# Feed-forward groups computed with features on the partitions

### What does this kernel compute?

```python
# first block, once
h = rms_norm(x, norm_ffn_pre[l])
f = (jax.nn.silu(h @ w_ffn_gate[l]) * (h @ w_ffn_up[l])) @ w_ffn_down[l]
x = x + rms_norm(f, norm_ffn_post[l])
...
def swiglu(h, w_gu, w_down):
    g, u = jnp.split(h @ w_gu, 2, axis=-1)      # D_FF_2 = 2816 columns each
    return (jax.nn.silu(g) * u) @ w_down
...
# second block: two rounds of
x = x + 0.5 * swiglu(rmsnorm(x, ffn1_norm[l]), ffn1_w_gu[l], ffn1_w_down[l])
...                                             # the mixer of the round
x = x + 0.5 * swiglu(rmsnorm(x, ffn2_norm[l]), ffn2_w_gu[l], ffn2_w_down[l])
```

### What was edited?

The gate and up columns are interleaved by 256 in place of 512, which makes eleven groups of 512 columns (256 gate, 256 up) in a layer. Groups 0 and 1 are computed as before and turned. Groups 2 to 10 take 128 weight columns as the stationary operand: the high part of the weights meets the high and low activations in one matmul of 512 columns (AT0 now holds both beside each other), the low part meets the high activations in one of 256. The two halves of a bank are then added: ScalarE copies the right half out, VectorE adds the left. As tokens now lie along the row, the norm's factor is spread over the partitions once in a layer (RSF) and multiplied into the gate by VectorE; the up half's factor is left to the output of the down product (RSH). The result needs no turn. These groups use four PSUM banks each, 0 to 3 and 4 to 7 by turns.

```diff
-        AT0 = sb("AT0h", [128, 8, S], F32R), sb("AT0l", [128, 8, S], F32R)
+        AT0B = sb("AT0", [128, 2, 8, S], F32R)
+        AT0 = AT0B[:, 0], AT0B[:, 1]
...
+            RSF = sb("RSF", [128, S], F32, c1)
...
-        PB = [ctx.enter_context(nc.psum_tensor(f"PB{i}", [128, 512], F32)) for i in range(8)]
+        PX = ctx.enter_context(nc.psum_tensor("PX", [128, 8, 512], F32))
+        PB = [PX[:, i, :] for i in range(8)]
...
-            gate, upper = [], []
-            for g in range(5):
-                gate.append(product(wgu, 1024 * g, 512, AT0, P, blocks=4 if by_blocks and g == 0 else 0))
-                upper.append(product(wgu, 1024 * g + 512, 512, AT0, Q, lead=LEAD if by_blocks and g == 0 else 0))
-            gate.append(product(wgu, 5120, 512, AT0, P))
+            groups = [product(wgu, 0, 512, AT0, P, blocks=4 if by_blocks else 0),
+                      product(wgu, 512, 512, AT0, Q, lead=LEAD if by_blocks else 0)]
+            for g in range(2, NG):
+                groups.append(product(wgu, 512 * g, 512, AT0, (0, 1, 2, 3) if g % 2 else (4, 5, 6, 7), features=True,
+                                      wide=True))
             down = [product(wd, 512 * c, 512, FT, (Q, P)[c], (0, 22), blocks=blocks_out if c else 0) for c in range(2)]
-            return gate, upper, down
+            return groups, down
...
-            bank = p.banks[b // 2 if p.features else b]
+            bank = p.banks[b // 2 if p.features and not p.wide else b]
...
-                if p.features:
+                if p.wide:
+                    f = slice(j + b * 128, j + b * 128 + 128)
+                    e.matmul(PB[bank].rearrange("p (h s) -> p h s", h=2), h[:, f], AT0B[:, :, kx, :], start=start,
+                             stop=False, skip_group_check=True)
+                    ins = e.matmul(PB[bank][:, 0:S], l[:, f], p.src[0][:, kx, :], start=False, stop=stop,
+                                   skip_group_check=True)
+                elif p.features:
                     start = start and b % 2 == 0
...
+            eps = D * EPS
+            if n == "f1":
+                e.wait_ge(*on("rs", ("f0", "half")))
+                eps = RSH["f0"][:, b:b + 1]
+            e.scalar_tensor_tensor(sb_, ss[:, b:b + 1], eps, ss[:, 2 + b:3 + b], ALU.add, ALU.add).then_inc(*up("dve"))
             e.wait_ge(*last("dve"))
...
             root(e, SP[n], RS[n], TM[n], 2, D ** 0.5, "rs", n)
+            if n == "f0":
+                e.tensor_scalar(RSH[n], SP[n], EPS, None, ALU.mult).then_inc(*up("rs", (n, "half")))
+            elif n in RSH:
+                e.wait_ge(*on("rs", n))
+                e.tensor_scalar(RSH[n], RS[n], 0.5, None, ALU.mult).then_inc(*up("rs", (n, "half")))
 
...
         def act_silu(e, f, g, b):
+
             p = F[f][0][g]
             e.wait_ge(*on("mm", p.end(b)))
             if g == 0:
                 e.wait_ge(*on("rs", f"f{f}"))
-            if g >= 2:
-                e.wait_ge(*on("hT", (f, g - 2)))
-            e.activation(silu_out(f, g, b), PB[p.banks[b]][:, 0:512 if g < 5 else 256], ACT.Silu,
+            e.activation(SR[:, 2 * g + b, 0:256], PB[p.banks[b]][:, 0:256], ACT.Silu,
                          scale=RS[f"f{f}"][:, b:b + 1]).then_inc(*up("f_silu", (f, g, b)))
 
         def dve_mult(e, f, g, b):
-            sl = silu_out(f, g, b)
-            if g < 5:
-                e.wait_ge(*on("mm", F[f][1][g].end(b)))
+            s = SR[:, 2 * g + b, 0:256]
             e.wait_ge(*on("f_silu", (f, g, b)))
-            e.scalar_tensor_tensor(sl, upper_out(f, g, b), RS[f"f{f}"][:, b:b + 1], sl, ALU.mult,
-                                   ALU.mult).then_inc(*up("f_mult", (f, g, b)))
-
-        def h_parts(f, g):
-            return 2 if g < 5 else 1
+            e.tensor_tensor(s, PB[F[f][0][g].banks[b]][:, 256:512], s, ALU.mult).then_inc(*up("f_mult", (f, g, b)))
 
         def pe_turn_h(e, f, g):
             e.wait_ge(*on("f_mult", (f, g, 1)))
-            for q in range(h_parts(f, g)):
-                bank = 4 + 2 * (g % 2) + q
-                if g >= 2:
-                    e.wait_ge(*on("f_lo", (f, g - 2, q)))
-                else:
-                    for s, key in H_FREE[f].get(bank, ()):
-                        e.wait_ge(*on(s, key))
-                key = (f, g) if q == h_parts(f, g) - 1 else (f, g, q)
-                turned(e, bank, [SR[:, 2 * (g % 2) + b, t * 128:t * 128 + 128] for t in (2 * q, 2 * q + 1)
-                                 for b in range(2)], "hT", key)
-
-        def act_h_hi(e, f, g, q):
-            t = 4 * g + 2 * q
-            e.wait_ge(*on("hT", (f, g) if q == h_parts(f, g) - 1 else (f, g, q)))
-            e.activation(FT[0][:, t:t + 2, :].rearrange("p t s -> p (t s)"), PB[4 + 2 * (g % 2) + q][:, :],
-                         ACT.Copy).then_inc(*up("f_hi", (f, g, q)))
-
-        def dve_h_lo(e, f, g, q):
-            t = 4 * g + 2 * q
-            e.wait_ge(*on("f_hi", (f, g, q)))
-            e.tensor_tensor(FT[1][:, t:t + 2, :].rearrange("p t s -> p (t s)"), PB[4 + 2 * (g % 2) + q][:, :],
-                            FT[0][:, t:t + 2, :].rearrange("p t s -> p (t s)").bitcast(F32),
-                            ALU.subtract).then_inc(*up("f_lo", (f, g, q)))
+            turned(e, F[f][0][g].banks[0], [SR[:, 2 * g + b, t * 128:t * 128 + 128] for t in range(2) for b in range(2)],
+                   "hT", (f, g))
+
+        def pe_spread(e, f):
+
+            n = f"f{f}"
+            e.wait_ge(*on("rs", n))
+            e.wait_ge(*on("f_mult", (f, 0, 1)))
+            turned(e, F[f][0][0].banks[1], [RS[n][:, b:b + 1].broadcast_to([128, 128]) for b in range(2)], "rsP", n)
+
+        def act_spread(e, f):
+            e.wait_ge(*on("rsP", f"f{f}"))
+            e.activation(RSF[:, :], PB[F[f][0][0].banks[1]][:, 0:S], ACT.Copy).then_inc(*up("rsb", f"f{f}"))
+
+        def group_rooms(f, g):
+
+            b0 = F[f][0][g].banks[0]
+            rooms = [SR[:, 2 * (g % 2) + i, :].rearrange("p (t s) -> p t s", t=2) for i in range(2)]
+            sums = [[PX[:, b0 + 2 * i:b0 + 2 * i + 2, S * j:S * j + S] for j in range(2)] for i in range(2)]
+            return rooms, sums
+
+        def act_right(e, f, g, i):
+
+            rooms, sums = group_rooms(f, g)
+            if g < 4:
+                e.wait_ge(*on("hT", (f, g - 2)))
+            else:
+                e.wait_ge(*on("f_lo" if i else "f_mult", (f, g - 2)))
+            e.wait_ge(*on("mm", F[f][0][g].end(2 * i + 1)))
+            e.activation(rooms[i], sums[i][1], ACT.Copy).then_inc(*up("f_right", (f, g, i)))
+
+        def dve_gate(e, f, g):
+            (x, _), (sums, _) = group_rooms(f, g)
+            e.wait_ge(*on("f_right", (f, g, 0)))
+            e.tensor_tensor(x, sums[0], x, ALU.add).then_inc(*up("f_gate", (f, g)))
+            if g == 2:
+                e.wait_ge(*on("rsb", f"f{f}"))
+            e.wait_ge(*on("f_gate", (f, g)))
+            e.tensor_tensor(x, x, RSF[:, :].unsqueeze(1).broadcast_to([128, 2, S]), ALU.mult).then_inc(*up("f_rs", (f, g)))
+
+        def act_silus(e, f, g):
+            (x, _), _ = group_rooms(f, g)
+            e.wait_ge(*on("f_rs", (f, g)))
+            e.activation(x, x, ACT.Silu).then_inc(*up("f_silu", (f, g)))
+
+        def dve_up(e, f, g):
+            (_, u), (_, sums) = group_rooms(f, g)
+            e.wait_ge(*on("f_right", (f, g, 1)))
+            e.tensor_tensor(u, sums[0], u, ALU.add).then_inc(*up("f_up", (f, g)))
+
+        def dve_mults(e, f, g):
+            (x, u), _ = group_rooms(f, g)
+            e.wait_ge(*on("f_silu", (f, g)))
+            e.wait_ge(*on("f_up", (f, g)))
+            e.tensor_tensor(u, u, x, ALU.mult).then_inc(*up("f_mult", (f, g)))
+
+        def turned_h(f, g):
+
+            if g < 2:
+                return PB[F[f][0][g].banks[0]].rearrange("p (t s) -> p t s", t=2)
+            return group_rooms(f, g)[0][1]
+
+        def act_h_hi(e, f, g):
+            e.wait_ge(*on("hT" if g < 2 else "f_mult", (f, g)))
+            e.activation(FT[0][:, 2 * g:2 * g + 2, :], turned_h(f, g), ACT.Copy).then_inc(*up("f_hi", (f, g)))
+
+        def dve_h_lo(e, f, g):
+            e.wait_ge(*on("f_hi", (f, g)))
+            e.tensor_tensor(FT[1][:, 2 * g:2 * g + 2, :], turned_h(f, g), FT[0][:, 2 * g:2 * g + 2, :].bitcast(F32),
+                            ALU.subtract).then_inc(*up("f_lo", (f, g)))
 
         def dve_down(e, f, c, b):
-            n = f"n{f}"
-            p, x = F[f][2][c], X[:, b, c * 512:c * 512 + 512]
+            p, x, n = F[f][1][c], X[:, b, c * 512:c * 512 + 512], f"f{f}"
             e.wait_ge(*on("mm", p.end(b)))
-            e.scalar_tensor_tensor(x, PB[p.banks[b]][:, :], 0.5, x, ALU.mult,
+            if c == b == 0:
+                e.wait_ge(*on("rs", (n, "half")))
+            e.scalar_tensor_tensor(x, PB[p.banks[b]][:, :], RSH[n][:, b:b + 1], x, ALU.mult,
                                    ALU.add).then_inc(*up("xadd", (NEXT[f], c, b)))
 
         NEXT = {1: "ev", 2: "f3", 3: "od", 4: "out"}
```

(242 more changed lines are left out.)

1 line of the change is left out of this document (removed).

### Where does the old version spend its time?

The page is one execution under the profiler, slowest core; times in us unless marked ns, Lnnn a source line. Parts: engine busy times, 40 slices in busy tenths (PEclk is TensorE's granted clock), DMA queues, the critical chain, the costliest instruction groups (busy, mean ns, idle before and its releaser), DMA issues.

```text
span 1410.9 us, 18057 instructions
## 1 busy us (share of the span) xinstructions
PE 1388.5 (98%) x6740; PEld 1158.0 (82%) x6740; DVE 885.4 (63%) x1327; ACT 771.7 (55%) x1164; POOL 53.5 (4%) x62
## 2 busy tenths in 40 slices
PE   8999999999999999999999999999999999999999
PEld 7898788788887888888788888888888877888887
DVE  6999856665545655556977555555555594665543
ACT  6679944554545544445866454445444576554441
POOL 2021000000000000000000000000000070000000
PEclk9999999999999999999999999999999999999999
DMA  8544456476665566566346665566655540376651
GB/s 309 176 122 134 152 162 182 133 224 180 192 185 173 176 186 189 182 187 200 111 159 199 190 184 188 185 189 183 189 181 191 158 141 28 120 217 186 190 183 60
DMA packets 127206, 242.55 MB, mean 172 GB/s; under 512 B 7568, under 2 KB 13328, under 8 KB 127120
## 3 DMA queue, kind: packets, MB, share of 16 engines
q1 hardware_dynamic: 126208, 239.15, 55.3%
q0 software_dynamic: 624, 2.10, 0.4%
q10 hardware_dynamic: 288, 0.14, 0.0%
HBM read 240.31 MB, written 1.05 MB: 171 GB/s over the span
## 4 chain that ended last, share of the span: by engine, by line
PE 93%; DVE 4%; ACT 2%; issue 1%; DMA 0%; SPq 0%; ACTq 0%; DVEq 0%
PE PB L347 27%; PE PB L349 27%; PE PB L348 27%; PE PB L393 5%; PE PB L638 2%; PE PB L527 1%; DVE WL L320 1%; PE PB L341 1%; PE PB L343 1%; PE PB L342 1%; ACT WH L314 1%; PE PB L531 0%; DMA X<-in_x_dram 0%; PE PB L1041 0%; PE PB L851 0%
## 5 line engine op out<-in xcount | busy, mean ns | idle before, releaser
L320 DVE TENSOR_TENSOR WL<-RAW,WH 128x1024 fp32r<-128x1024 f32 (+2 forms) x454 | 554.0, 1227 | 438.5 <-ACT WH L314 436.9
L314 ACT ACTIVATE WH<-RAW 128x1024 fp32r<-128x1024 f32 (+2 forms) x454 | 476.2, 1053 | 506.0 <-PE PB L349 494.7
L347 PE MATMUL PB<-WH,AT0h 128*128 128x512 f32 (+3 forms) x1248 | 493.2, 395 | 6.0 <-DVE AT0l L1287 6.0
L349 PE MATMUL PB<-WH,AT0l 128*128 128x512 f32 (+3 forms) x1248 | 482.7, 387 | 0.0
L348 PE MATMUL PB<-WL,AT0h 128*128 128x512 f32 (+3 forms) x1248 | 482.2, 386 | 0.0
L347 PEld LDWEIGHTS PB<-WH,AT0h 128*128 128x128 f32 x1248 | 235.5, 189 | 53.0 <-issue 8.6
L349 PEld LDWEIGHTS PB<-WH,AT0l 128*128 128x128 f32 x1248 | 235.3, 189 | 47.5
L348 PEld LDWEIGHTS PB<-WL,AT0h 128*128 128x128 f32 x1248 | 235.5, 189 | 46.2 <-issue 2.2
L347 PE MATMUL PB<-WH,FTh 128*128 128x512 f32 x440 | 171.9, 391 | 0.0
L349 PE MATMUL PB<-WH,FTl 128*128 128x512 f32 x440 | 171.3, 389 | 0.0
L348 PE MATMUL PB<-WL,FTh 128*128 128x512 f32 x440 | 171.2, 389 | 0.0
(11 more groups left out here) (315 smaller groups left out, 1081.3 us busy)
## 6 DMA issues: line engine op xcount, KB each, us to landing
RAW<-in_ffn_w_gu_dram SPq DMA_DIRECT2D x132, 512.0 KB, 3.7
RAW<-in_ffn_w_gu_2b_dram SPq DMA_DIRECT2D x88, 512.0 KB, 3.7
RAW<-in_w_in_dram SPq DMA_DIRECT2D x44, 512.0 KB, 3.8
RAW<-in_ffn_w_down_dram SPq DMA_DIRECT2D x44, 512.0 KB, 3.3
RAW<-in_ffn_w_down_2b_dram SPq DMA_DIRECT2D x44, 512.0 KB, 3.3
RAW<-in_w_ffn_down_dram SPq DMA_DIRECT2D x22, 512.0 KB, 3.7
RAW<-in_ev_w_in_dram SPq DMA_DIRECT2D x20, 512.0 KB, 3.6
RAW<-in_w_rnn_out_dram SPq DMA_DIRECT2D x8, 512.0 KB, 3.9
```

What stands on the lines that cost most here:

```text
L314: e.activation(WH[i % NHL][:, 0:m], RAW[i % NRAW][:, 0:m], ACT.Copy).then_inc(*up("hi", i))
L320: e.tensor_tensor(WL[i % NHL][:, 0:m], RAW[i % NRAW][:, 0:m], WH[i % NHL][:, 0:m].bitcast(F32), ALU.subtract).then_inc(*up("lo", i))
L347: e.matmul(o, p.src[0][:, kx, t], h[:, j:j + p.n], start=start, stop=False)
L349: ins = e.matmul(o, p.src[1][:, kx, t], h[:, j:j + p.n], start=False, stop=stop)
```

### What were the times without the change?

| | |
|---|---|
| time, median of 3 | 1411.84 us (1408.5 to 1412.55) |
| the profiled execution | 1412.74 us, span 1410.9 us |
| TensorE matmul (PE) busy | 1388.5 us, 98%, x6740 |
| TensorE weight load (PEld) busy | 1158.0 us, 82% |
| VectorE (DVE) busy | 885.4 us, 63% |
| ScalarE (ACT) busy | 771.7 us, 55% |
| chain of waits, share by engine | PE 93%, DVE 4%, ACT 2%, issue 1% |
| granted TensorE clock, mean | 0.996 |

### What was expected?

TensorE, busy 98% of the span, was taken to bound the feed-forward layers. 1411.8 us + 9.6 for dearer matmuls - 18.7 for dropped transposes gave 1402.7; with border losses 1403 us, range 1398 to 1411.

### What happened to the run time?

Run time stayed within half a per cent, down by 0.16%.

The changed kernel takes 1409.6 us (median), the kernel before 1412.1 us in the same set of runs: a ratio of 0.9984, 95% interval 0.9977 to 0.9992. That is 2.5 us less, 0.16% (about 1 to 3 us by the interval), where 9 us less was forecast. The profiled execution spans 1407.6 us, before 1410.9 us. One of the twelve executions of the changed kernel took 1968.7 us at a mean granted clock of 0.655, where the others had 0.995 to 0.998; it is left out of the ratio.

A forecast was written before the change was run, and what follows sets the result against it.

The forecast's parts named there:

- the price of a pair: Feed-forward products on TensorE: one 512-column and one 256-column matmul take 0.347 us; four pairs replacing six matmuls add 9.6 us.
- The term for the transposes: Turning hidden values in the feed-forward layers: 34 fewer transposes a layer at 0.11 us, five layers, give 18.7 us back.
- VectorE would not hold TensorE up: Feed-forward groups: VectorE busy 8.4 us of the 11.1 us a group lasts on TensorE, no new wait of note expected.
- The strongest rival named, VectorE in the way: VectorE, behind ScalarE, delays low parts or banks about 0.3 us in each of 45 groups: 1417 us; chance of slower 0.09.

### Why the forecast had the right sign and the wrong size

**The outcome and its main cause.** The change gives TensorE about 19 us back by dropping transposes and takes about 17 us by a dearer mixture of matmuls; 2.5 us remain (1412.1 to 1409.6 us). The forecast had 9.1 us. The step that failed is the price of a pair, one matmul of 512 columns and one of 256. It was put at the sum of what each costs in a run of its own kind, 227 + 120 = 347 ns. In four of the five feed-forward layers of the changed kernel a pair takes 353.3 ns; only in the fifth it takes 346.7 ns. What was sized at 9.6 us (1440 pairs, each 6.7 ns over the 340 ns that the same columns cost as 1.5 matmuls of 512) is 1152 x 13.3 + 288 x 6.7 ns = 17.3 us, 7.7 us more. That is the whole of the 6.6 us that the forecast was off, and 1.1 us besides.

**That the order of long and short matmuls is most of the cause** was shown by changing it alone. With the same matmuls in the order long, long, short, short the kernel took 1402.65 us and a pair's worth took 348.3 ns in every layer, where the strict alternation had 352.0 ns on the mean of all layers; that takes back 3.7 of the 5.3 ns by which a pair missed its price. With each long matmul cut into two short ones, so that no two kinds follow each other, every matmul took 120 ns in every layer, exactly what such matmuls cost in an earlier stage of the kernel before. That a long matmul keeps its 227 ns in this stage when only long ones surround it was not measured; but the same pairs at 346.7 ns in the fifth layer show that the instructions by themselves do not force the higher price. What was suspected first, that the moved operand consists of two runs 8 KB apart, is not the cause: with both runs side by side three layers still took 353.3 ns a pair. Nor is it another engine: the only new waits of TensorE are 0.4 and 0.2 us, neither of them at a pair.

**Why layers differ.** The stream of pairs settles at one of two paces, and what went before decides at which. Two executions of the changed kernel had the same pace in the same layers. When four transposes were put ahead of each of 40 groups, 35 of these blocks changed the pace within a layer: 25 of 45 groups ran at 353.3 ns, 20 at 346.7. In the changed kernel itself the same is seen at its few remaining transposes: all five layers begin at 353.3 ns, all five run at about 347 ns behind the block of six, and only the fifth stays there behind the block of four. So the fifth layer, which met the forecast price in both executions, does not bear out adding the two prices: its pairs only fell into the cheaper pace. What inside TensorE makes the two paces was not measured and stays open. The weight loads are a suspect that is only argued: blocks of transposes, each with 128 columns to move and a load of 128 columns of weights, start every (1.03 - 0.27) / 7 = 0.109 us in the trace before (1.03 us for eight, 0.27 us the duration of one). If the load is what spaces them, a load of about that length has to fit beneath each short matmul, whose successor starts 0.120 us later. The Trainium skill, page "TensorE: Matmul & The Clock Gate", section "LDWEIGHTS (loading the stationary operand)", puts a load at columns / 1.2 ns; for 128 columns that makes an estimate of 107 ns. The spacing of the transposes, 109 ns, agrees with it. The same page, section "Back-to-back issue gap", says that the spacing in a stream of loads and matmuls is set by both operations, which fits a price that depends on the neighbours. Its sustained 131 ns for 512 columns does not hold for this kernel, where such matmuls start every 227 ns.

**The term for the transposes was right.** Forecast: 34 fewer a layer at 0.11 us, 18.7 us. Measured in the traces: 5 x 0.88 + 0.45 = 4.85 us a layer before, 0.66 + 0.44 = 1.10 us after, 18.8 us over five layers. Putting 160 transposes in raised the time by 15.3 us; 17.6 us for them, less 2.3 us because more groups then ran at the shorter pace.

**That VectorE would not hold TensorE up was right.** It was expected to be busy 8.4 us of 11.1 us in a group, 76%. Busy time by window, changed kernel, second and fifth layer (us of PE, PEld, DVE, ACT, POOL, then granted clock, DMA share, GB/s):

```profile
524.00:535.00 11.00, 11.00 (x65) 9.55 (x64) 7.70 (x10) 6.25 (x8) 0.00 (x0) 1.00 0.64 180
1290.00:1301.00 11.00, 11.00 (x66) 9.61 (x65) 8.00 (x9) 6.16 (x9) 0.00 (x0) 1.00 0.65 190
```

VectorE is busy 70 to 73% there, and the granted clock is 1.00 (2.4 GHz) in both, so the clock does not tell the two paces apart either. The 82 us of added VectorE work cost TensorE no more than the one wait of 0.4 us.

**The sum.** 17.3 - 18.8 = -1.5 us. Read directly, from the first matmul of group 2 to the thirteenth of the down product, the five layers together took 528.4 us before and 526.0 us after, -2.4 us. Of the 0.9 us between the two, 0.2 us are three blocks of eight transposes that took longer before than the 0.88 us counted here; the rest is not assigned. The medians give -2.5 us, the profiled spans -3.3 us, of which 0.5 us is a shorter wait for the first load of the input. The measured 1409.6 us lies inside the stated range of 1398 to 1411 us, at its slow end, but not for a reason that the range was drawn for: no term of it allowed for a dearer matmul. The chance of 0.80 went to a gain of more than 0.3%, and the gain was 0.16%. The strongest rival named, VectorE in the way, did not occur.

### What carries over to other kernels?

Read the price of a matmul from the distance of starts in the mixture in which it will run; two prices taken from uniform streams of 512 and of 256 columns may not add up. When a change trades transposes or other overhead for more, shorter matmuls on a TensorE that is 98% busy, a few nanoseconds for each of 1440 matmuls are as large as the whole gain, so the order of long and short ones is worth trying at once: here the order alone gave about 5 us more by the starts of the matmuls, twice the 2.5 us that the change itself gave.

### What did the runs show of the hardware?

- Matmuls of 512 and 256 columns in strict alternation ran in one of two repeating cycles, 353.3 ns a pair (350, 361, 349 ns in turn) or 346.7 ns (343, 350 ns in turn), at a granted clock of 1.00, for hundreds of pairs without a break. The same program fell into the same cycle in the same layer in two executions; a pause for four transposes changed it 35 times in 40.
- In the order long, long, short, short the cost was 348.3 ns for a pair's worth in all layers; 256 columns among their like cost 120 ns (weights stationary), 512 among their like 227 ns (activations stationary).
- A moved operand in two runs of 256 values 8 KB apart cost no more than one run of 512: 353.3 ns a pair in the first layer with either, 346.7 ns in the fifth.
